# Writing out a two-layer loop and turning the next layer's first rows inside the last gate chunk

## The diff under test

- The hardware loop over the two layers becomes program text written twice on every engine; per-layer copies of vectors go, constants replace counts from registers. The inner loops over feed-forward chunks stay.
- The first two turns of each layer's first norm move into the chunk before: at tile 20 of 32 of d1 for layer 0, at tile 4 of 8 of Lgate1 for layer 1. The other two turns stand at tiles 3 and 4 of the layer's first chunk La_up0.
- ScalarE and VectorE split the first three units of La_up0 before the previous chunk's second half of h is written, and take the squares of the first half of h there too.
- The last chunk's update of h (d1, and Lgate1 of both layers) is done in two quarters of 256 columns, so s_h counts three steps and not two. The embedding is scaled by its row factor ahead, and the gate's sigmoid is multiplied with it in one operation. A one-column sigmoid stands ahead of the first gate sigmoid.
- The first weight unit of Lgate0 is split before the embedding's squares and products instead of behind them.

```diff
-RESIDUAL = Plan([("o", 2), ("d", 2)], [("La_dn", 2), ("Lout_a", 2), ("Lout_c", 2), ("Lb_dn", 2), ("Lgate", 2)])
+RESIDUAL = Plan([("o", 2), ("d", 3)], [("La_dn", 2), ("Lout_a", 2), ("Lout_c", 2), ("Lb_dn", 2), ("Lgate", 3)])
...
+def norm_turn(layer, k):
+
+    if k >= 2:
+        return "La_rest", k - 2, layer
+    return ("norm_in", k, None) if layer == 0 else ("La_next", k, layer - 1)
...
+            def norm_first(layer):
+
+                for k in (0, 1):
+                    name, n, of = norm_turn(layer, k)
+                    turned_hi(x2_hi, name, n, vec2[:, layer, V2["ffn1"]:V2["ffn1"] + KD], of, at=2 * k)
...
-            split("d1")
-
...
+            wait(act, s_h, RESIDUAL.at("d", 1))
+            act.wait_ge(s_rope2, 1)
+            half_squares(0)
+            split("d1", units=range(12, 13))
+            norm_first(0)
+            split("d1", units=range(13, N_UNITS["d1"]))
+            split("La_up0", 0, units=range(3))
...
+                split("Lgate0", layer, units=[0])
+                embedding_squares(0)
+                split("Lgate0", layer, units=[1])
                 for k in (2, 3):
                     turned_hi(x_hi, "Lraw", k, None, layer)
-
-            with act.Fori(0, layers) as layer:
-                split("La_up0", layer, units=range(1))
-                act.wait_ge(s_cur, layer + 1)
-                for k in range(4):
-                    turned_hi(x2_hi, "La_norm", k, vcur[:, V2["ffn1"]:V2["ffn1"] + KD], layer)
-                    if k == 1:
-                        split("La_up0", layer, units=range(1, 3))
-                split("La_up0", layer, units=range(3, 4))
+                split("Lgate0", layer, units=[2])
+                embedding_squares(1)
+                split("Lgate0", layer, units=[3])
+
+            def embedding_squares(c):
+
+                b = chunk_done(f"Lple{c}", layer)
+                for t in range(TT):
+                    squared = sig[:, t, :] if c == 0 else ysq[:, 2 * t:2 * t + 2, :].rearrange("p k s -> p (k s)")
+                    act.activation(squared, acc[b][:, t, :], ACT.Square, scale=1.0 / D ** 0.5,
+                                   accum_out=stat[:, STATS["ple"] + c * TT + t:STATS["ple"] + c * TT + t + 1]).then_inc(s_ple, 1)
+
+            for layer in range(layers):
+                split("La_up0", layer, units=[3])
+                for k in (2, 3):
+                    name, n, of = norm_turn(layer, k)
+                    turned_hi(x2_hi, name, n, vec2[:, layer, V2["ffn1"]:V2["ffn1"] + KD], of, at=2 * k)
+                split("La_up1", layer, units=[0])
                 wait(act, s_h, RESIDUAL.at("La_dn", 0, layer))
-                for c in range(2):
-                    half_squares(c)
+                half_squares(1)
                 root(stat[:, 0:TT], "La_norm", bias=eps, layer=layer)
-                swiglu("a", mix_boundary, layer)
+                swiglu("a", mix_boundary, layer, 1)
...
-                for c in range(2):
-                    if c == 1:
-                        split("Lgate0", layer, units=range(2))
-                    b = chunk_done(f"Lple{c}", layer)
-                    for t in range(TT):
-                        squared = sig[:, t, :] if c == 0 else ysq[:, 2 * t:2 * t + 2, :].rearrange("p k s -> p (k s)")
-                        act.activation(squared, acc[b][:, t, :], ACT.Square, scale=1.0 / D ** 0.5,
-                                       accum_out=stat[:, STATS["ple"] + c * TT + t:STATS["ple"] + c * TT + t + 1]).then_inc(s_ple, 1)
                 root(stat[:, STATS["e"]:STATS["e"] + TT], "Lple", bias=eps, layer=layer)
-                split("Lgate0", layer, units=range(2, 4))
-                split("Lgate1", layer)
-                for c in range(2):
-                    b = chunk_done(f"Lgate{c}", layer)
-                    if c == 1:
-                        wait(act, s_h, RESIDUAL.at("Lgate", 1, layer))
-                    act.activation(sig[:, :, :], acc[b][:, :, :], ACT.Sigmoid).then_inc(acc_free[b], 1)
-            act.wait_ge(s_h, 4 + RESIDUAL.per_layer * layers)
-            for c in range(2):
-                half_squares(c)
-            act.wait_ge(s_sums, 6 + ROOTS.per_layer * layers + 1)
+                split("Lgate1", layer, units=range(3))
+                warm = stat[:, STATS["warm"]:STATS["warm"] + 1]
+                act.activation(warm, eps, ACT.Sigmoid)
+                b = chunk_done("Lgate0", layer)
+                act.activation(sig[:, :, :], acc[b][:, :, :], ACT.Sigmoid).then_inc(s_sigs, 1)
+                split("Lgate1", layer, units=[3])
+                if layer + 1 < layers:
+                    split("La_up0", layer + 1, units=[0])
+                wait(act, s_h, RESIDUAL.at("Lgate", 1, layer))
+                half_squares(0)
+                if layer + 1 < layers:
+                    split("La_up0", layer + 1, units=[1])
+                    norm_first(layer + 1)
+                    split("La_up0", layer + 1, units=[2])
+                b = chunk_done("Lgate1", layer)
+                for q in range(2):
+                    cols = slice(q * HALFW, (q + 1) * HALFW)
+                    act.activation(sig[:, :, cols], acc[b][:, :, cols], ACT.Sigmoid).then_inc(s_sigs, 1)
+            wait(act, s_h, RESIDUAL.at("Lgate", 3, layers - 1))
+            half_squares(1)
+            wait(act, s_sums, ROOTS.at("Lple", 2, layers - 1))
...
-            split("d1", units=range(U, N_UNITS["d1"]))
-
-
-            def swiglu(f, layer, between=lambda i: None):
+            split("d1", units=range(U, 13))
+            norm_first(0)
+            split("d1", units=range(13, N_UNITS["d1"]))
+            split("La_up0", 0, units=range(3))
...
-            def vectors_of(layer):
-
-                dve.tensor_copy(vcur[:, :], vec2[:, bass.ds(layer, 1), :].rearrange("p o v -> p (o v)")).then_inc(s_cur, 1)
-                dve.wait_ge(s_cur, layer + 1)
-
-            vectors_of(0)
-            add_residual("d1", 1, 1.0)
-            with dve.Fori(0, layers) as layer:
-                chain.enter(layer)
-                split("La_up0", layer, units=range(1))
-                for k in range(4):
-                    turned_lo(x2_hi, x2_lo, "La_norm", k, vcur[:, V2["ffn1"]:V2["ffn1"] + KD], layer)
-                    if k != 2:
-                        split("La_up0", layer, units=[1 + (k + 1) // 2])
+            b = chunk_done("d1")
+            for q in range(2):
+                cols = slice(q * HALFW, (q + 1) * HALFW)
+                hq = h[:, :, COLS + q * HALFW:COLS + (q + 1) * HALFW]
+                dve.tensor_tensor(hq, acc[b][:, :, cols], hq, ALU.add).then_inc(s_h, 1)
+            wait(dve, s_h, RESIDUAL.at("d", 3))
+            dve.sem_inc(acc_free[b], 1)
+            for layer in range(layers):
+                split("La_up0", layer, units=[3])
+                for k in (2, 3):
+                    name, n, of = norm_turn(layer, k)
+                    turned_lo(x2_hi, x2_lo, name, n, vec2[:, layer, V2["ffn1"]:V2["ffn1"] + KD], of, at=2 * k)
+                split("La_up1", layer, units=[0])
                 row_factors("La_norm", layer)
...
-                for i in range(2):
-                    dve.tensor_copy(scur[:, i * PAIRS:(i + 1) * PAIRS],
-                                    sinks[:, bass.ds(layer, 1), :].rearrange("p o (n i) -> p i (o n)", i=2)[:, i, :])
-                link(dve.tensor_copy(tcur[:, :], taps2[:, bass.ds(layer, 1), :].rearrange("p o v -> p (o v)")))
...
-                for k in (2, 3):
-                    turned_lo(x_hi, x_lo, "Lraw", k, None, layer)
-                for c in range(2):
+                split("Lgate0", layer, units=[0])
+
+                def embedding(c):
+
                     b = chunk_done(f"Lple{c}", layer)
                     wait(dve, s_ple, Count(2 * (c + 1), [(layer, 4)]))
                     cols = slice(c * COLS, (c + 1) * COLS)
                     dve.tensor_tensor(e_ple[:, :, cols], acc[b][:, :, :],
-                                      gn[:, bass.ds(layer, 1), cols].to_broadcast([P, TT, COLS]),
+                                      gn[:, layer:layer + 1, cols].to_broadcast([P, TT, COLS]),
                                       ALU.mult).then_inc(acc_free[b], 1)
-                    split("Lgate0", layer, units=[c])
+
+                embedding(0)
+                split("Lgate0", layer, units=[1])
+                for k in (2, 3):
+                    turned_lo(x_hi, x_lo, "Lraw", k, None, layer)
+                split("Lgate0", layer, units=[2])
+                embedding(1)
+                split("Lgate0", layer, units=[3])
                 at, e = STATS["ple"], STATS["e"]
                 rooted(dve.tensor_tensor(stat[:, e:e + TT], stat[:, at:at + TT], stat[:, at + TT:at + 2 * TT], ALU.add),
                        "Lple", layer)
                 link(dve.reciprocal(stat[:, e:e + TT], stat[:, e:e + TT]))
-                split("Lgate0", layer, units=range(2, 4))
-                split("Lgate1", layer)
```

(119 more changed lines are left out.)

45 lines of the change are left out of this document (21 added, 24 removed).

## The program it belongs to

```python
for i in range(DEPTH_2):   # 2
    h = h + 0.5 * _swiglu_ffn(_rms_norm(h, ffn1_norm[i]), ffn1_w_gate_up[i], ffn1_w_down[i])
    u = _rms_norm(h, mix_norm[i])
    q, k, v, ca, cg = jnp.split(u @ w_in[i], SPLITS, axis=-1)
    ...
    mixed = jnp.concatenate([_rms_norm(attn, ...), _rms_norm(conv, ...)], axis=-1)
    h = h + mixed @ w_out[i]
    h = h + 0.5 * _swiglu_ffn(_rms_norm(h, ffn2_norm[i]), ffn2_w_gate_up[i], ffn2_w_down[i])
    e = _rms_norm(p[i] @ w_ple[i], ple_norm[i])
    h = h + jax.nn.sigmoid(h @ w_ple_gate[i]) * e
return _rms_norm(h, final_norm)
```

## The kernel as it stood

| | before |
|---|---|
| time, median of 3 (lowest to highest) | 1509.02 us (1508.52 to 1510.69) |
| profiled execution, its span | 1508.21 us, 1506.6 us |
| TensorE (matmul) busy | 1441.1 us, 96% |
| TensorE weight load busy | 1187.3 us, 79% |
| VectorE busy | 883.6 us, 59% |
| ScalarE busy | 791.0 us, 53% |
| granted TensorE clock, mean | 0.989 |
| chain that ended last | PE 87%, ACT 4%, DVE 4%, issue 3% |

### One profiled run, no edit

How to read it: one execution, slowest core, us unless ns; L and a number is a source line. 1 busy time by engine, 2 the same in 40 slices (tenths; PEclk the granted TensorE clock), 3 DMA queues, 4 the chain that set the end, 5 groups by cost and what they waited for, 6 DMA issues and landing times.

```text
span 1506.6 us, 22996 instructions
## 1 busy us (share of the span) xinstructions
PE 1441.1 (96%) x8271; PEld 1187.3 (79%) x8271; DVE 883.6 (59%) x1175; ACT 791.0 (53%) x1203; POOL 14.0 (1%) x29
## 2 busy tenths in 40 slices
PE   6999999999999999998999999799999989999995
PEld 4888888888878888886788887688888867888884
DVE  4876766665545556556755555565554666555555
ACT  5688764554345444463654444464444736544444
POOL 2000000000000000000000000000000000000000
PEclk9999999999999999999999999899999999999998
DMA  8763355655557655451476554556654514666540
GB/s 225 212 214 112 112 168 182 196 181 171 192 188 213 189 184 182 140 168 45 131 207 189 172 195 142 158 185 183 190 183 142 182 45 122 202 187 187 181 154 29
DMA packets 132784, 250.11 MB, mean 166 GB/s; under 512 B 8736, under 2 KB 16352, under 8 KB 132688
## 3 DMA queue, kind: packets, MB, share of 16 engines
q1 hardware_dynamic: 130256, 244.91, 51.9%
q0 software_dynamic: 1360, 3.70, 1.4%
q10 hardware_dynamic: 1072, 0.24, 0.1%
HBM read 247.77 MB, written 1.05 MB: 165 GB/s over the span
## 4 chain that ended last, share of the span: by engine, by line
PE 87%; ACT 4%; DVE 4%; issue 3%; ACTq 1%; DMA 0%; DVEq 0%
PE acc L1962 26%; PE acc L1964 25%; PE acc L1963 25%; PE turn L1975 5%; PE acc L2336 2%; DVE w_lo L1187 1%; ACT w_hi L639 1%; PE turn L2024 1%; PE pair L2003 1%; ACT xs L651 1%; PE pair L2400 0%; ACTq L730 0%; PE pair L1997 0%; ACT x_hi L698 0%; DVE h L1255 0%
## 5 line engine op out<-in xcount | busy, mean ns | idle before, releaser
L1187 DVE TENSOR_TENSOR w_lo<-stage,w_hi 128x1024 fp32r<-128x1024 f32 (+2 forms) x480 | 562.9, 1184 | 419.0 <-ACT w_hi L639 409.7
L639 ACT ACTIVATE w_hi<-stage 128x1024 fp32r<-128x1024 f32 (+2 forms) x480 | 486.0, 1028 | 459.4 <-PE acc L1964 452.7
L1962 PE MATMUL acc<-w_hi,x_hi 128*128 128x512 f32 (+2 forms) x1296 | 515.3, 398 | 22.4 <-DVE x_lo L1243 11.1
L1964 PE MATMUL acc<-w_hi,x_lo 128*128 128x512 f32 (+2 forms) x1296 | 503.2, 388 | 0.0
L1963 PE MATMUL acc<-w_lo,x_hi 128*128 128x512 f32 (+2 forms) x1296 | 502.9, 388 | 0.0
L1962 PEld LDWEIGHTS acc<-w_hi,x_hi 128*128 128x128 f32 x1296 | 245.3, 189 | 75.0 <-DVE x_lo L1243 11.6
L1964 PEld LDWEIGHTS acc<-w_hi,x_lo 128*128 128x128 f32 x1296 | 245.0, 189 | 51.1
L1963 PEld LDWEIGHTS acc<-w_lo,x_hi 128*128 128x128 f32 x1296 | 245.5, 189 | 46.0 <-issue 0.2
L1962 PE MATMUL acc<-w_hi,g_hi 128*128 128x512 f32 x352 | 137.9, 392 | 0.0
L1964 PE MATMUL acc<-w_hi,g_lo 128*128 128x512 f32 x352 | 137.1, 389 | 0.0
L1963 PE MATMUL acc<-w_lo,g_hi 128*128 128x512 f32 x352 | 137.0, 389 | 0.0
(11 more groups left out here) (318 smaller groups left out, 1137.7 us busy)
## 6 DMA issues: line engine op xcount, KB each, us to landing
stage<-in_ffn_w_gate_up SPq DMA_DIRECT2D x176, 512.0 KB, 3.7
stage<-in_ffn_w_down SPq DMA_DIRECT2D x88, 512.0 KB, 3.5
stage<-in_w_in SPq DMA_DIRECT2D x64, 512.0 KB, 3.8
stage<-in_w_ff SPq DMA_DIRECT2D x64, 512.0 KB, 3.8
stage<-in_w_out SPq DMA_DIRECT2D x16, 512.0 KB, 3.9
stage<-in_w_ple_gate SPq DMA_DIRECT2D x16, 512.0 KB, 3.6
stage<-in_w_lru_up SPq DMA_DIRECT2D x8, 512.0 KB, 3.8
stage<-in_w_o SPq DMA_DIRECT2D x8, 512.0 KB, 3.4
```

The lines of the kernel that those rows point to most:

```text
L639: act.activation(w_hi[:, n.slot(SPLIT), 0:t, 0:w], stage[:, n.slot(STAGE), 0:t, 0:w], ACT.Copy).then_inc(hi_done, 1)
L1187: dve.tensor_tensor(w_lo[:, n.slot(SPLIT), 0:t, 0:w], stage[:, n.slot(STAGE), 0:t, 0:w], w_hi[:, n.slot(SPLIT), 0:t, 0:w].bitcast(F32), AL ...
L1962: pe.matmul(dst, xh, wh, start=kt == 0, stop=False)
L1964: mm = pe.matmul(dst, xl, wh, start=False, stop=kt == last)
```

## Forecast, written ahead of the run

TensorE, 87% of the chain and busy 96% of the span, was taken as the bound, so only gaps could go: 11.1 + 2.6 + 3.5 + 1.0 + 1.5 = 19.7 us, less 0.7 us kept back, gives 1490.0 us, range 1485 to 1496.

## Timing with the edit

The edit saved 1.3% of the run time.

| | before | changed |
|---|---|---|
| time, median of 4 (lowest to highest) | 1509.2 us (1508.52 to 1510.69) | 1488.72 us (1488.6 to 1491.59) |
| profiled execution: its span | 1506.6 us | 1486.8 us |
| granted TensorE clock, mean | 0.989 | 0.995 |

The ratio is 0.987, 95% interval 0.9858 to 0.9883: faster by 1.3%. The forecast was 1490.0 us in 1485 to 1496.

A forecast was written before the change was run, and what follows sets the result against it.

The forecast's parts named there:

- all 11.1 us of TensorE's waits for turned rows: Heads of both layers: TensorE's two waits for turned rows of h, 2.8 and 8.28 us, should all go.
- 2.6 us of slow matmuls behind the longer wait: Behind the 8.28 us gap: 12 matmuls took 5.29 us for 2.7 us usual; 2.6 us of low clock goes.
- 3.5 us for two weight units: Lgate0 in both layers: it began 1.74 us late for a weight unit behind the embedding's work; 3.5 us goes.
- 1.0 us for smaller waits: Heads of layers and inside the gate: of the smaller waits for w_lo, about 1 us goes.
- The end: VectorE's 2.62 us wait for squares: half taken earlier gives 1.3 us, quarters overlapping sigmoid and update 0.2 us more.
- The 0.7 us held back: Tiles 3 and 4: 0.7 us kept back for short waits, where a turn has one tile's time to be read.
- idle time in text written twice: Stalls on each engine as text is fetched; over 22 us needed to end slower, at 1512 us; slower given 0.02.

## Afterwards

### Why the prediction came out right, and where its sum was off

**The heads of the two layers.** The prediction took all 11.1 us of TensorE's waits for turned rows as lost time that would go, with 2.6 us of slow matmuls behind the longer wait. All of it went, and two waits of 0.2 and 0.3 us for weight units with it: the head of layer 0 gained 3.4 us, that of layer 1 11.5 us, the same in two traces. This is the main cause of the faster time: 14.9 of the 23.0 us gained at the places that the prediction named. Of the 11.5 us, two parts were told apart. Writing out the loop alone shortened TensorE's wait at layer 1 from 8.28 to 5.25 us (4.0 us with slow matmuls): VectorE's 3.24 us of idle time at the loop's turn and ScalarE's table load of 1.28 us were gone. Putting the turns alone back behind the last gate chunk brought back 3.73 us of wait and 6.7 us in all, and the kernel took 1494.21 us where the changed one takes 1488.72 us. The remaining 0.8 us, the weight units split ahead and the quarters among it, was not measured apart. The prediction did not separate these parts, and did not need to for the sum.

The Trainium skill, "ScalarE activation tables: per-element evaluation and per-set limits", section "Table sets in the compiler and the runtime", states that the compiler's back end places table loads per block. By that rule the trace agrees: the load ahead of the first weight copy of layer 1 stood in the loop's kernel and in no written-out one.

**The clock.** The prediction tied the slow matmuls to the gap. Before, 12 matmuls behind the wait of 8.28 us took 5.29 us, for 2.7 us at the usual pace; with no gap the granted clock was 1.00 there. With 3.73 us of wait put back the slow pace came back too, three matmuls in 1.28 us. The link was right, its size is loose: the same 3.73 us of wait cost 2.8 us of slow matmuls in one kernel and 1.4 us in another, and behind a wait of 2.8 us at layer 0 slow matmuls stood in one trace and not in the other. The Trainium skill, "TensorE: Matmul & The Clock Gate", section "Wait — 56ns, not 53.3ns?", gives 426.7 ns from start to start at 1.2 GHz for 512 columns; the trace agrees with 427 ns (1.28 us for three).

**Lgate0, the first gate chunk.** The prediction gave 3.5 us for two weight units that came 1.74 us late, and 1.0 us for smaller waits. The late start was sized rightly: both waits of 1.74 us are gone, and with the old order alone put back each layer waited 1.72 us. The smaller waits that went are 0.26, 0.21 and 0.36 us, the first two at the heads. The two sites gained 3.7 and 2.7 us, 6.4 in all. What the sum left out is 1.4 us of slow matmuls in layer 0, which stood in the same timeline that the wait of 1.74 us was read from (0.63 us each from 941.26 to 943.82 us, for 0.39 us), and small terms behind both late starts.

**The end.** 1.5 us forecast, 1.7 us measured behind the last matmul: VectorE's wait for the squares fell from 2.62 to 1.40 us, and from the start of the last sigmoid to the end of the last add the two quarters took 3.37 us, for 3.72 us before.

**What it kept back, and what it ruled out.** The 0.7 us held back for turns at tiles 3 and 4 was not spent: no wait for them shows. Its sum of sites was 19.7 us, and they gained 3.4 + 11.5 + 6.4 + 1.7 = 23.0 us. What the sum left out on the slower side is idle time in text written twice: the prediction named it, with over 22 us as what it would need to end slower, and then gave it no term. Pauses without a semaphore behind them were there, in the kernel before too. In layer 1 the convolution took 21.5 us before and 23.0 to 24.7 us in six traces of written-out text, with a pause ahead of its last 5 or 6 matmuls in all six, which the loop's text had not, and low clock within it in five. The stretch around it lost 4.1 us in the first trace of the changed kernel and 0.9 us in the second, and 2.4 us with the loop alone written out. The stretch of layer 0 gained 1.3 us in the first trace, where the granted clock was 1.00 for 0.89 before, and lost 0.1 us in the second, where it was 0.89 again. With 0.4 us lost elsewhere, 23.0 us comes down to 19.8 us in the first trace and 21.6 us in the second; the ratios of the times, 0.987 and 0.9873, give 19.6 and 19.2 us. So the time came out as near the forecast as it did partly by luck: gains sized 3.3 us too small and losses left out nearly cancel.

Writing out the loop is not shown to be a gain by itself: alone it took 1508.0 us, ratio 0.9998, though the head of layer 1 won 4.0 us in its trace. What it gives is that the next layer's turns can stand in the last chunk of the one before. Whether that could be had with the loop kept was not tried. With the turns of both heads and the old order around Lgate0 put back together the kernel took 1499.21 us, so about half of the gain hangs on these three places, and the other half on the written-out loop, the weights split ahead, the quarters and the early squares together, of which only the loop was run alone.

### What to carry to other kernels

Where one engine fills the span, list its waits and ask of each which instruction of another engine stands ahead of the one it waits for. Moving the turn of the next stage's operand into the last chunk, and a first weight unit ahead of side work, gave each of these waits back in full. Read also the matmuls behind a gap: at their low clock they cost from nothing up to four fifths of the wait again (1.4 us behind 1.74 us). Do not credit a written-out loop with the idle time at its turn until the time is measured. And take a second trace before a difference is explained: the stretch of short matmuls differed by 3.3 us between two traces of one kernel.

### What was not expected of the hardware

- Short matmuls (32x256, 128 in 2.75 us) pause behind every 128, mostly for 0.7 or 1.0 us, with no semaphore that they wait for, with a loop and without. Each of the longer pauses, 60 in seven traces, ends 1.2 to 1.6 us after a 16 KB packet of the instruction queue has landed. The second copy of the text had one pause more, ahead of its last 5 or 6 matmuls, in six traces of six, as its pauses stand 16 matmuls (15 where only the loop was written out) earlier at the same period of 128.
- The turn of a hardware loop over a long body left VectorE idle for 3.24 us and ScalarE for 1.95 us, with seven packets of the instruction queues around it; in written-out text there were none, and VectorE went on 0.04 us after the add had ended (967.45 to 967.49).
- The low clock does not follow the length of a gap alone: waits of 2.77 and 2.85 us at the same place were followed by slow matmuls behind the shorter and by none behind the longer.
